# One layer of a hybrid decoder: the expert output rows of two token tiles as a full read of V with TensorE products, in place of gathered rows

### What is the reference?

```python
PEER_HEADS, PEER_KEYS, PEER_TOPK, D_MODEL = 8, 128, 16, 2048
PEER_EXPERTS = PEER_KEYS * PEER_KEYS                     # 16384 rows in U and in V

def block(xi):                                           # xi: 128 tokens x 2048
    ...                                                  # two top-16 searches per head, then
    cidx = i1[..., :, None] * PEER_KEYS + i2[..., None, :]
    top_s, pos = lax.top_k(cand, PEER_TOPK)
    idx = jnp.take_along_axis(cidx, pos, axis=-1)        # (128, 8 heads, 16)
    gate = jax.nn.softmax(top_s, axis=-1)
    hid = jax.nn.gelu(jnp.einsum('td,thkd->thk', xi, expert_u[idx]), approximate=False)
    return jnp.einsum('thk,thkd->td', gate * hid, expert_v[idx])
hp = hp + peer(rmsnorm(hp, norm_ffn), ...)
```

### What was edited?

The two whole tiles of the later group (two sets of 8 groups, called dense) keep their gathered U items but lose their 256 V items. The order of sets becomes: the first group's, dense 0, dense 1, and last the packed set of part tiles, which keeps its V items and has token and sum buffers of its own. So the stream has 832 items instead of 1088, and 396 of them fall in `rest_of_experts`.

For the dense tiles all of V is read once, in 128 loads of 1 MB, where load c holds the rows r*128+c, r on the partitions. Expert r*128+c of token t needs its weight at [r, t] of a matrix for that c. These matrices (`wide_act`, for 64 values of c at a time) are made on chip. The indices are split into r and c on VectorE, and TensorE turns them and the weights around. Then for each four tokens (a quad) VectorE makes a one-hot matrix of r (128 choices x 128) and one of c times the weight (128 choices x 64), TensorE multiplies the two for each token, and ScalarE copies the four results into `wide_act`. There are 64 quads for each half of the c. Then TensorE multiplies each load of V with the matrices of both tiles, eight products of 128x128 by 128x512 for each load, and adds up in PSUM over 64 loads; after each half ScalarE stages the sums and GpSimd adds them to the output by DMA. A load waits for a free one of 4 places.

The marks in `Marks` set the order on each engine. The first half's quads are put among the items: those of dense 0 at every third U item of dense 1, those of dense 1 one behind each of 32 items after its last U items. The second half's quads have a mark beyond the last item, so they stand behind all items. On TensorE they stand behind the 64 loads of the first half. The TensorE fold of packed sums is gone; their parts go out by separate accumulating DMAs.

```diff
-        "iota": np.broadcast_to(np.arange(TOPK + 1)[None, :], (P, TOPK + 1)),
+        "iota": np.broadcast_to(np.arange(P)[None, :], (P, P)),
...
-        for group, parts, groups, folds in (
-            (FIRST, [prompt_part(0, FIRST, 1)], HEADS, 1),
-            (FIRST, [split(r, FIRST, 0, slice(T0, T0 + half)) for r in range(2)], HEADS // 2, 1),
+        for group, parts, groups, second, dense in (
+            (FIRST, [prompt_part(0, FIRST, 1)], HEADS, False, None),
+            (FIRST, [split(r, FIRST, 0, slice(T0, T0 + half)) for r in range(2)], HEADS // 2, False, None),
             (FIRST, [self.Part(r * NS, FIRST, 0, slice(0, NS), r * HEADS // fold, y_sample) for r in range(fold)],
-             HEADS // fold, fold),
-            (LATER, [prompt_part(0, LATER, 0)], HEADS, 1),
+             HEADS // fold, False, None),
+            (LATER, [prompt_part(0, LATER, 0)], HEADS, False, 0),
+            (LATER, [prompt_part(0, LATER, 1)], HEADS, False, 1),
             (LATER, [split(r, *p) for r in range(2) for p in ((FIRST, 0, slice(T0 + half, P)), (LATER, 2, slice(0, LATER.rows[2])))],
-             HEADS // 2, 2),
-            (LATER, [prompt_part(0, LATER, 1)], HEADS, 1),
+             HEADS // 2, True, None),
         ):
-            self.sets.append(self.Set(group, parts, groups, self.sets[-1].end if self.sets else 0, places, folds,
-                                      group is LATER and folds > 1))
+            self.sets.append(self.Set(group, parts, groups, self.sets[-1].end if self.sets else 0, places, second, dense))
             places += 0 if self.sets[-1].whole else TOPK * groups
+        self.dense = [s for s in self.sets if s.dense is not None]
         self.groups = self.sets[-1].end
-        self.items = 2 * TOPK * self.groups
         self.set_of = [s for s in self.sets for _ in range(s.groups)]
         self.cut = max(s.end for s in self.sets if s.group is FIRST)
-        self.known = 2 * TOPK * self.cut
+        self.order, self.place, self.weighed_at = [], {}, {}
+        self.place_run(0, self.cut)
+        self.known = len(self.order)
+        self.place_run(self.cut, self.groups)
+        self.items = len(self.order)
...
+    def place_run(self, first, end):
+        for turn in range(first, end + 2):
+            us = [(0, turn, k) for k in range(TOPK)] if turn < end else []
+            given = turn - 2 >= first and self.set_of[turn - 2].dense is None
+            vs = [(1, turn - 2, k) for k in range(TOPK)] if given else []
+            if given:
+                self.weighed_at.setdefault(len(self.order), []).append(turn - 2)
+            both = [item for pair in zip(us, vs) for item in pair] if us and vs else us + vs
+            for item in both:
+                self.place[item] = len(self.order)
+                self.order.append(item)
+            if us and self.set_of[turn].dense is not None:
+                self.weighed_at.setdefault(len(self.order) + 4, []).append(turn)
...
-        self.sums = sb(self.nc.sbuf_tensor("ex_sums", [P, len(self.folding), D], F32))
-        self.fold = sb(ps("ex_fold", [P, D], F32))
+        self.wide_wt.append(sb(self.nc.sbuf_tensor("ex_wide_wt2", [P, HEADS * TOPK], F32)))
...
-    def sums_out(self, pool, s):
-        source = self.sum_of(s)
-        if s.folds == 1:
-            pool.wait_ge(self.sem["consumed"], self.last_v(s) + 1)
-        else:
-            pool.wait_ge(self.sem["staged"], self.folding.index(s) + 1)
-            source = self.sums[:, self.folding.index(s), :]
+            for due, part in self.outs.get(i, []):
+                self.sum_out(pool, due, part)
+    def sum_out(self, pool, s, part):
+        pool.wait_ge(self.sem["consumed"], self.last_v(s) + 1)
+        if self.y_outs:
+            pool.wait_ge(self.sem["y_out"], 16 * self.y_outs)
         alone(pool, self.sem["admitted"])
-        for r, part in enumerate(s.out):
-            if any(part.slot == other.slot for other in s.out[:r]):
-                pool.wait_ge(self.sem["y_out"], 16 * self.y_outs)
-                alone(pool, self.sem["admitted"])
-            pool.dma_start(part.y_rows, source[part.on, :], accum_op=ALU.add).then_inc(self.sem["y_out"], 16)
-            self.y_outs += 1
-    def fold_sums(self, pe):
-        for n, s in enumerate(self.folding):
-            pe.wait_ge(self.sem["consumed"], self.last_v(s) + 1)
-            if n > 0:
-                pe.wait_ge(self.sem["staged"], n)
-            rows = P // s.folds
-            for c in range(0, D, BANK):
-                for r in range(s.folds):
-                    last = self.nc.tensor.matmul(self.fold[0:rows, c:c + BANK], self.mem["cst"]("ident", r * rows, (r + 1) * rows),
-                                                 self.sum_of(s)[:, c:c + BANK], start=(r == 0), stop=(r == s.folds - 1))
-            last.then_inc(self.sem["folded"], 1)
-    def stage_sums(self, act):
-        for n, s in enumerate(self.folding):
-            self.gelu(act, self.last_v(s) + 1)
-            act.wait_ge(self.sem["folded"], n + 1)
-            rows = P // s.folds
-            self.nc.scalar.copy(self.sums[0:rows, n, :], self.fold[0:rows, :]).then_inc(self.sem["staged"], 1)
-        self.gelu(act, self.items)
+        pool.dma_start(part.y_rows, self.sum_of(s)[part.on, :], accum_op=ALU.add).then_inc(self.sem["y_out"], 16)
+        self.y_outs += 1
...
+        wt = self.wt[:, g % 2, :]
+        if s.dense is not None:
+            wt = self.wide_wt[s.dense][:, (g - s.first) * TOPK:(g - s.first + 1) * TOPK]
+        self.nc.vector.tensor_tensor(wt, self.act[:, g % 2, :], self.gates(s, g), ALU.mult).then_inc(self.sem["weighed"], 1)
...
+PLACES = 4
+QUAD = 4
+CHALF = KEYS // 2
+QUADS = P // QUAD
+def quad_of(n):
+    return n // (2 * QUADS), n // QUADS % 2, n % QUADS * QUAD
+def rest_of_experts(nc, ins, mem, stream):
+    cst, lead, start = mem["cst"], mem["lead"], stream.taken
+    ready = [max(start, stream.last_u(s) + 5) for s in stream.dense]
+    AGAIN = 112
+    v_rows = ins["peer_v"][0].rearrange("(r c) d -> c r d", c=KEYS)
+    def code_mark(d):
+        return ready[d] + 0.1
+    def quad_mark(n):
+        half, d, t = quad_of(n)
+        q = t // QUAD
+        if half == 0:
+            return ready[d] + (3 - 2 * d) * q + 0.2
+        return ready[1] + QUADS + AGAIN + d * QUADS + q + 0.2
+    def out_mark(half):
+        return quad_mark(2 * QUADS) + 8 if half == 0 else stream.items - 8
     with ExitStack() as ctx:
         stream.more(ctx)
+        sem = {n: nc.alloc_semaphore(f"rest_{n}") for n in
+               ["split", "coded", "turned", "codes", "hot_ready", "built", "kept", "used", "staged", "passed", "dense_out"]
+               + [f"v_in{i}" for i in range(PLACES)]}
+        def sb(name, shape, dt=F32):
+            return ctx.enter_context(nc.sbuf_tensor(f"rest_{name}", shape, dt))
+        wide_act, v_more = sb("wide_act", [P, 2, CHALF, P]), sb("v_more", [P, PLACES - 2, D])
+        hot_row, hot_col = sb("hot_row", [P, 2, QUAD, KEYS]), sb("hot_col", [P, 2, QUAD, CHALF])
+        code_int = sb("code_int", [P, 2, P], I32)
+        turned, code = mem["S_kept"][:, 0:6, :], mem["S_kept"][:, 6:8, :]
+        sums = wide_act[:, 1].rearrange("p c t -> p (c t)").rearrange("p (n d) -> p n d", d=D)
+        acc = ctx.enter_context(nc.psum_tensor("rest_acc", [P, 2, D], F32))
         block = ctx.enter_context(nc.Block())
+        def v_place(n):
+            return lead.rows[:, n % PLACES, :] if n % PLACES < 2 else v_more[:, n % PLACES - 2, :]
         @block.sync
         def _(sp):
             stream.spread(sp, LATER)
+            for c in range(KEYS):
+                if c >= PLACES:
+                    sp.wait_ge(sem["used"], c - PLACES + 1)
+                sp.dma_start(v_place(c), v_rows[c]).then_inc(sem[f"v_in{c % PLACES}"], 16)
         @block.gpsimd
         def _(pool):
-            stream.gather(pool, stream.items)
+            def gathers():
+                for i in range(stream.issued, stream.items):
+                    yield i
+                    stream.gather(pool, start, i + 1)
+            def dense_sums():
+                for half in range(2):
+                    yield out_mark(half)
+                    pool.wait_ge(sem["staged"], half + 1)
+                    alone(pool, sem["passed"])
+                    for s in stream.dense:
+                        pool.dma_start(s.parts[0].y_rows, sums[:, s.dense, :], accum_op=ALU.add).then_inc(sem["dense_out"], 16)
+            Marks(gathers(), dense_sums()).run()
             pool.wait_ge(stream.sem["y_out"], 16 * stream.y_outs)
+            pool.wait_ge(sem["dense_out"], 64)
         @block.scalar
         def _(act):
-            stream.stage_sums(act)
+            def gelus():
+                for i in range(start, stream.items):
+                    yield i + 0.01
+                    stream.gelu(act, i + 1)
+            def columns():
+                for n in range(4 * QUADS):
+                    half, d, t = quad_of(n)
```

(195 more changed lines are left out.)

### What does the profiler show before the change?

How to read it: one execution, slowest core, us unless ns; L and a number is a source line. 1 busy time by engine, 2 the same in 40 slices (tenths; PEclk the granted TensorE clock), 3 DMA queues, 4 the chain that set the end, 5 groups by cost and what they waited for, 6 DMA issues and landing times. The chain is left out here.

```text
span 4437.4 us, 35313 instructions
## 1 busy us (share of the span) xinstructions
PE 2369.9 (53%) x11697; PEld 1879.6 (42%) x11697; DVE 3281.7 (74%) x4293; ACT 587.6 (13%) x1463; POOL 2373.6 (53%) x1345
## 2 busy tenths in 40 slices
PE   6999999988589999989749774100000000000000
PEld 5888888777466666666537553000000000000000
DVE  2333333305789999989876888999998899999998
ACT  2222222301112222222210011000000000000000
POOL 1001001001445555555465544888887888888886
PEclk8999999999789999999959887555555555555555
DMA  6766666487789999999999964999999999999998
GB/s 174 223 206 208 195 195 200 138 307 236 267 341 407 406 412 413 409 379 401 368 371 411 398 248 170 397 422 422 420 422 389 413 422 422 421 417 419 407 418 352
DMA packets 444573, 1513.70 MB, mean 341 GB/s; under 512 B 42684, under 2 KB 276848, under 8 KB 278488
## 3 DMA queue, kind: packets, MB, share of 16 engines
q0 software_dynamic: 161840, 1158.85, 64.4%
q1 hardware_dynamic: 269880, 251.94, 17.7%
q10 hardware_dynamic: 12672, 100.67, 5.7%
HBM read 1384.96 MB, written 126.21 MB: 341 GB/s over the span
## 5 line engine op out<-in xcount | busy, mean ns | idle before, releaser
L1962 DVE SCALAR_TENSOR_TENSOR ex_y<-ex_ring,ex_wt,ex_y 128x2048 f32<-128x2048 f32 x538 | 1272.2, 2365 | 102.2 <-DMA ex_ring<-in_peer_v_dram,idx_all 47.3
L1947 DVE CUSTOM_DVE_ANT_0 ex_ring<-ex_ring,ex_xi 128x2048 f32<-128x2048 f32 x544 | 1244.3, 2290 | 125.0 <-DMA ex_ring<-in_peer_u_dram,ex_idx_s 49.9
L1869 POOL DMA_INDIRECT ex_ring<-in_peer_u_dram,idx_all x384 | 791.2, 2060 | 310.8 <-DVE ex_hid L1947 207.0
L1869 POOL DMA_INDIRECT ex_ring<-in_peer_v_dram,idx_all x384 | 762.8, 1986 | 240.5 <-issue 118.3
L1901 PE MATMUL ex_fold<-ex_y,const 128*32 128x512 f32 (+1 forms) x48 | 24.9, 682 | 1113.2 <-DVE ex_y L1962 1113.2
L870 PE MATMUL heads_b_pj<-xnT_b,lead 128*128 128x304 f32 x2048 | 601.3, 431 | 15.2 <-DVE mixT_b L1539 9.4
L1901 PEld LDWEIGHTS ex_fold<-ex_y,const 128*32 128x32 f32 (+1 forms) x48 | 6.3, 137 | 1131.3 <-DVE ex_y L1962 1114.5
L1869 POOL DMA_INDIRECT ex_ring<-in_peer_u_dram,ex_idx_s x160 | 317.8, 1986 | 206.9 <-DVE ex_hid L1947 154.7
L870 PEld LDWEIGHTS heads_b_pj<-xnT_b,lead 128*128 128x128 f32 x2048 | 373.9, 195 | 126.5 <-issue 15.2
L1869 POOL DMA_INDIRECT ex_ring<-in_peer_v_dram,ex_idx_s x160 | 289.3, 1808 | 199.6 <-DVE ex_y L1962 133.1
L870 PE MATMUL heads_a_pj<-xnT_a,heads_a_w 128*128 128x256 f32 x1216 | 316.2, 398 | 1.8 <-DMA heads_a_w<-in_w_in_dram 1.8
(11 more groups left out here) (590 smaller groups left out, 4036.9 us busy)
## 6 DMA issues: line engine op xcount, KB each, us to landing
lead<-w_scratch SPq DMA_DIRECT2D x64, 1024.0 KB
heads_a_w<-in_w_in_dram SPq DMA_DIRECT2D x38, 1024.0 KB, 6.2
w_scratch<-heads_a_w ACTq DMA_DIRECT2D x38, 1024.0 KB, 4.2
lead<-in_w_in_dram SPq DMA_DIRECT2D x26, 1024.0 KB, 5.7
w_scratch<-lead ACTq DMA_DIRECT2D x26, 1024.0 KB, 4.1
out_a_w<-in_w_out_dram SPq DMA_DIRECT2D x7, 2048.0 KB, 14.4
w_out_scratch<-out_a_w ACTq DMA_DIRECT2D x7, 2048.0 KB, 9.4
out_b_w<-w_out_scratch SPq DMA_DIRECT2D x7, 2048.0 KB, 12.8
```

Of the source, the lines that this page charges most:

```text
L1869: pool.indirect_dma_start(self.ring[:, i % RING, :], None, self.tables[which], bass.IndirectOffsetOnAxis(ap=self.index(s, g, k), axis=0)). ...
L1947: nc.vector.tensor_tensor_reduce(ring, ring, self.tokens(s)[:], 1.0, 0.0, ALU.mult, ALU.add, self.hid[:, g % 2, k:k + 1]).then_inc(self.se ...
L1962: nc.vector.scalar_tensor_tensor(y, ring, wt, y, ALU.mult, ALU.add).then_inc(self.sem["consumed"], 1)
```

### How fast was the old version?

| what | value |
|---|---|
| measured, median of 3 runs | 4440.7 us (4428.32 to 4443.52) |
| the profiled execution's own time (span) | 4437.4 us |
| DVE (VectorE) busy | 3281.7 us, 74% |
| POOL (GpSimd) busy, nearly all of it the issue of gathers | 2373.6 us, 53% |
| PE (TensorE) busy | 2369.9 us, 53% |
| ACT (ScalarE) busy | 587.6 us, 13% |
| moved by the gathers' DMA queue | 1158.85 MB, 64.4% of 16 engines' span |
| all DMA | 1513.70 MB, 341 GB/s in the mean |

### What did the forecast say?

DMA was taken to bound the kernel from about 2780 us on. First half's end at 4010 us, plus 90 for quads, 230 for products and 30 for staging and output, gave 4360 us, range 4250 to 4480 us.

### What happened to the run time?

The edit cost 5.0% of the run time.

The changed kernel took 4659.64 us in the median of 4 runs (4653.98 to 4661.94), against 4439.22 us (4428.32 to 4443.52) for the kernel before. The ratio is 1.0501, with a 95% interval from 1.0485 to 1.0516: 5% slower, 220 us. The time lies above the forecast range, and on the slower side of the kernel before where a faster one was forecast. The profiled execution had a span of 4658.8 us.

What follows compares the result with a forecast made beforehand.

Steps and rivals of the forecast that it cites:

- DMA bounds the end of the kernel before, and 128 transfers of 1 MB fewer take up to 324 us away: From about 2780 us on: 256 items of 1 MB go, 128 loads come, 324 us less DMA time.
- those of the first half slow the items among which they stand, until about 3620 us: First half's quads, about 1.1 us each, make VectorE the bound for 64 items, some 60 us more.
- A load costs 3.6 us of TensorE, since a product of 512 columns takes 0.45 us: Second half's 64 loads, their products alone on TensorE: 230 us, of which DMA alone would need 162.
- A record of 512 columns at half clock lasts 0.59 us, so 0.45 us is fair for full clock: Price of the V products: 0.45 us taken, from 0.21 us for 128x256 at full clock and 0.59 us at half clock.
- TensorE's first half lies beneath 392 us of DMA: After about 3620 us, 91 items and 64 loads share the DMA until about 4010 us, hiding the first half's products.
- The second half's quads take about 90 us: After the last item, the second half's 64 quads run with no item left: about 90 us.
- Staging and output take 30 us: Staging of sums and output were to add about 30 us to the total.
- The way to the other side that the forecast named: TensorE stays at half clock, 6.8 us a load: second half 435 us, end about 4570 us; chance of slower 0.20.

### Why was the prediction wrong?

The cause of the slowdown is the price of the products on TensorE. The change adds 1024 products of 128x128 by 128x512 in f32, which multiply the table V with the weights of two token tiles. Each takes 0.86 us, nearly all of them at full clock, so they are 884 us of TensorE, in two stretches of 442 us that both lie on the path that sets the end. The removed gathers, less the new work of building the weight matrices, give 423 us, as the kernel without the loads of V and nearly all products shows (4008 us against 4431 us). The products put 652 us on top of that (4660 us; 4662.5 us with all products and only four loads), which ends 5% above the kernel before. With the products of one tile alone the kernel took 4384 us, and with bf16 operands, 0.23 us a product, 4310 us: both faster than before, with the rest of the work in place.

Point by point:

- *DMA bounds the end of the kernel before, and 128 transfers of 1 MB fewer take up to 324 us away.* Right in mechanism. With neither loads nor products the items ended near 3850 us; 2780 + 396 x 2.53 us for the items and 60 us for the matrices among them make 3842. With cheap products (bf16) the items and half of the loads, which the forecast put until 4010 us, were done at 4010 us. With only four loads the same items were done at 3862 us, so it was the DMA engines and not GpSimd's issue of gathers that set their pace.
- *The matrices are built from one-hot pieces for four tokens at a time (a quad), by VectorE and then TensorE; those of the first half slow the items among which they stand, until about 3620 us.* Right in mechanism, and a little short in size: the first product of V started at 3634 us. VectorE was busy 199.83 of 200 us from 3200 to 3400 us, but a quad took 1.5 us of it (0.60 + 0.90) and not the 1.1 us of the forecast, whose own rows give 1.2 us.
- *A load costs 3.6 us of TensorE, since a product of 512 columns takes 0.45 us.* This step failed. It came from a row of 48 records in 10 us, 0.21 us for 256 columns, and took one record for one product. An f32 product leaves two records, and the line of that very row shows it, as does the line of the later group's projections:

```profile
L2055 PE MATMUL out_b_acc<-out_b_w,mixT_b x672: 379/379/483, 2335.2 to 2483.8; 128*128 128x256 f32 x112, 128*48 128x256 f32 x56
L2055 PE MATMUL out_b_acc<-lead,mixT_b x96: 379/379/767, 2310.6 to 2334.0; 128*128 128x256 f32 x64, 128*48 128x256 f32 x32
...
L870 PE MATMUL heads_b_pj<-xnT_b,lead x2048: 419/419/872, 1250.9 to 2212.1; 128*128 128x304 f32 x187
```

L2055 has 672 + 96 = 768 records, and the source issues 8 steps x 3 tiles x 16 slices = 384 products. L870 has 2048 records for 8 heads x 8 column blocks x 16 slices = 1024 products. So 0.21 us was half of a product of 256 columns, and 0.45 us about half of one of 512. A load took 6.9 us, and the second stretch 442 us in place of 230: 212 us more.

- *A record of 512 columns at half clock lasts 0.59 us, so 0.45 us is fair for full clock.* This reading was wrong too. The changed kernel's records of 512 columns last 592 ns in the median at a granted clock of 1.00. The 16 records of the kernel before were not all at half clock, as these rows of its trace show:

```profile
core 0: us, PE busy (x), PEclk, DMA share, GB/s
3857.00:3859.00 2.00, 1.46 (x2) 0.50 1.02 426
3859.00:3861.00 2.00, 2.00 (x3) 0.50 1.02 426
3861.00:3863.00 2.00, 2.00 (x5) 0.67 0.99 414
3863.00:3865.00 2.00, 2.00 (x6) 1.00 1.05 430
```

- *TensorE's first half lies beneath 392 us of DMA.* It failed by the same price: 64 loads need 442 us of TensorE, so the stretch ended at 4076 and not at 4010 us, 66 us more, 14 of them from its later start. With only four loads of V but all products the kernel still took 4662.5 us, so the loads were not on the path after 3634 us.
- *The second half's quads take about 90 us.* They took 117 us, 27 us more. VectorE's part was priced alone. It was busy 98 us of this stretch, and the bound was TensorE: 64 quads of 4 products each, 1.83 us a quad at half clock.
- *Staging and output take 30 us.* They took 24 us.

The sum with measured terms is 3634 + 442 + 4 + 117 + 442 + 20 = 4659 us. The forecast's terms, 4010 us for the end of the first half, 90 for quads, 230 for products and 30 for staging, miss by 66 + 27 + 212 - 6 = 299 us, which is 4659 against 4360.

The way to the other side that the forecast named was a TensorE at half clock and 6.8 us a load. The load did take 6.9 us, but the granted clock was 1.00 in both stretches apart from their first 5 us or so, so that the number came close was luck: the reason was another. The trace of the kernel before could have settled it with one division, records by products in the source.

The Trainium skill, page "FP8 and Floating Point Precision", section "TensorE Precision Notes", says that true FP32 takes 4 passes through the array. From it 4 x 512 columns, at one column in each cycle of 2.4 GHz, are 0.853 us, an estimate. The trace agrees: the product took 0.86 us in f32 and 0.23 us in bf16, where one pass at that rate would be 0.21 us, and the ratio is 3.7. That each of the two records holds two of the passes is likely, but no run shows it.

The product price, with the 2.5 us that DMA needs for a load where products cost less, accounts for the times with half the products, with four loads and with bf16 operands. Not tried: whether the two stretches could be laid under the U items, which would need the sums of the first of two tiles to start before the second tile's U items are done.

### What carries over to other kernels?

Before a time for each matmul from a profile is multiplied, divide the record count of its line by the products that the source issues, and take the spacing of starts in a busy stretch and not the mean of one. For f32 operands the ratio here was 2. Here a dense read of the table in place of gathered rows halved the bytes of that part (256 to 128 transfers of 1 MB), but each row read is then multiplied with the weights of every token. So first add up the time of the engine that takes the work over (1024 x 0.86 = 884 us). Then compare it with the time between the moment when its inputs are ready and the old end: 4437 - 3634 = 803 us here, which is already too short.

### What did the hardware show that was not expected?

TensorE kept half clock while it built the matrices of the second half (quads: 256 products of 64 columns, each with new weights), although its records fill the time. The stretch follows products at clock 1.00 and 3.7 us in which TensorE stands idle and ScalarE stages. The granted clock was still 1.00 from 4076 to 4078 us and 0.50 from 4080 us on:

```profile
core 0: us, PE busy (x) PEld busy (x) DVE busy (x) ACT busy (x) POOL busy (x), PEclk, DMA share, GB/s
4076.00:4100.00 24.00, 20.28 (x90) 19.48 (x90) 15.90 (x51) 7.40 (x13) 1.80 (x2) 0.56 0.59 132
4100.00:4120.00 20.00, 20.00 (x89) 19.08 (x88) 17.51 (x56) 4.15 (x12) 0.00 (x0) 0.50 0.00 1
```

TensorE is busy 20.00 of 20 us, with weight loads 19.08 of them, and the granted clock is 0.50 (1.2 GHz). The products of 512 columns begin at 4197 us, and from 4203 us on it is 1.00. With bf16 operands they followed the quads with a gap of only 0.4 us at 4129 us, and the clock was 1.00 from 4133 us on. In the quads a product of 64 columns took 58.4 / 128 = 0.46 us, more than half of one of 512 columns. How much of that is the clock and how much the loading of weights was not separated.
